# A two-layer mixer and expert network on one core: the shared expert is cut up and spread over two stages, the router's product is turned, and five expert weight buffers are held through both stages

## The chip, the cores and the metric

The kernel runs on one core of one Trainium2 chip. The metric is the device time of one execution in microseconds (us); it is the median of three runs. A profiled execution gives the trace from which the rows are read. Engines are named as the profile names them: PE (TensorE), DVE (VectorE), ACT (ScalarE), POOL (GpSimd) and SP (SyncE, which issues most transfers).

## The reference

Two layers work on 512 rows of x and 256 rows of ctx, 1024 wide, float32. Each layer mixes the rows by four kinds of attention, projects, and then runs a mixture of 64 experts with a shared expert beside them. Layer 1, the last, has only the 512 rows of x in its expert part. What matters here:

```
def _route(h, w_r, b_r):
    s = jax.nn.sigmoid(jnp.matmul(h, w_r, preferred_element_type=jnp.float32))
    sb = s + b_r.astype(jnp.float32)
    ...
    _, idx = lax.top_k(jnp.where(emask, sb, -jnp.inf), TOP_K)
    w = jnp.take_along_axis(s, idx, axis=1)
    w = w / jnp.sum(w, axis=-1, keepdims=True) * ROUTED_SCALE
    return idx, w

def _swiglu(x, wg, wu, wd):
    return (jax.nn.silu(x @ wg) * (x @ wu)) @ wd

def _moe(h, w_r, b_r, wg, wu, wd, swg, swu, swd):
    idx, wts = _route(h, w_r, b_r)
    return _moe_routed(h, idx, wts, wg, wu, wd) + _swiglu(h, swg, swu, swd)
```

Each row goes to 8 of 64 experts. An expert's hidden width is 256, the shared expert's too, so each of them has 2 MB of gate and up weights and 1 MB of down weights.

## The kernel before

Every layer is a sequence of stages, each a block in which five engines run their own programs and at whose end all wait for each other: the mixing stages, `route` (the router stage), `experts` (the expert stage) and `ffn_residual`. Rows are held in tiles of 128; layer 0 has six tiles (nt = 6), layer 1 four.

**route.** DVE makes the normalised rows H tile by tile (L1170, L1172); SP stores each to DRAM (L1035), and H has two buffers, so the third tile waits for the store of the first. PE turns them (L1076), ACT and DVE copy the turned rows to h2T. Then PE makes the router's logits (L1083) with the turned rows as the stationary operand and the router's 64 columns as the moving one: eight products of 64 columns for each tile. ACT takes the exponential (L1141), and a chain of small DVE operations (L1183 to L1223) picks the eight experts of each row (sel, L1218) and their weights (wts). Meanwhile PE makes the shared expert's gate and up products (L1090) in units of 16 products, one for each half of the hidden width and each piece of rows: in layer 0 two units over 512 rows and two over 256, in layer 1 two over 512. ACT's Silu (L1145) and a DVE product (L1228) follow each unit. PE then counts the rows of each expert (L1098), DVE works out blocks (L1231 to L1234), PE makes slots (L1115 to L1121), DVE makes the table that steers the expert stage (L1245 to L1271), and PE turns it (L1127). The down products of the shared expert (L1107, four for each tile) lie between these, two tiles at a time; ACT and DVE copy the sums to Ysh and SP stores them (L1051). The stage ends when all of these have landed.

SP's queue in route: two rows of the modulation (ab), the router's weights, the stores of H with the three loads of the shared expert among them, the weights of expert 0 (`load_expert`), zero rows, the routing weights, and the stores of Ysh. Only expert 0 has its buffer then; those of experts 1 to 4 are made in the expert stage, where the tiles of route have been given back.

**experts.** SP first issues the loads of experts 1 to 4, 3 MB each. DVE reads table entries, marks the slots of the first three passes (L1575, L1580) one after another; PE makes each pass's list of tokens (L1438); DVE turns it into an index (L1586 to L1591); POOL gathers the rows (L1384). PE turns the gathered rows (L1443) and the loop begins: for each pass of 128 slots (two half blocks of 64, each of one expert) gate and up products (L1463, 16 of them), the turning of the next rows, the down products of the pass before (L1472), the turning of the hidden units (L1450) and a list. SP refills a buffer when the last pass that needs it has had its products.

The lists, in PE's program before:

```
for b in range(AHEAD):
    if b:
        pe.wait_ge(index, b)
    pe.wait_ge(listed, b + 1)
    token_list()
pe.wait_ge(gathered[0], 16)
turn_rows(0)
```

Of the kernel before, what the change touches and what calls it, by code (L numbers as in the profile page):

```python
# [27 lines left out]
P = 128  # L28
# [26 lines left out]
NB = 5  # L55
NTHR = NROW // HB
# [34 lines left out]
def build(nc, t, stop=None):  # L91

    ctx = ExitStack()
    with ctx:
# [34 lines left out]
        for l in range(DEPTH):  # L129
# [11 lines left out]
            with ExitStack() as ffn:  # L141
                gm = sb(f"gm{l}", [P, nt, E], scope=ffn)
                table = sb(f"table{l}", [1, TAB_W], I32, scope=ffn)
                ex = ExpertBuffers(sb, ffn, l)
                route(env, l, nt, gm, table, ex)
                if stop == ("route", l):
                    break
                experts(env, l, nt, gm, table, ex)
# [7 lines left out]
class ExpertBuffers:  # L156
# [3 lines left out]
    def __init__(self, sb, scope, l):  # L160
        self.wgu = [sb(f"wgu0_{l}", [P, KD, 2 * FD], scope=scope)]
        self.wd = [sb(f"wd0_{l}", [P, 2, D], scope=scope)]
        self.X = [sb(f"X{j}_{l}", [P, HROW], scope=scope) for j in range(2)]
        self.Y = [sb(f"Y{j}_{l}", [P, D], scope=scope) for j in range(2)]

# [238 lines left out]
def mixer(v, l, g, nt, hT, wg, o_tok):  # L404
# [17 lines left out]
    s_bias, s_band, s_wup = S("bias_loaded"), S("bias_masked"), S("w_kv_up_loaded")  # L422
# [558 lines left out]
def route(v, l, nt, gm, table, ex):  # L981
# [7 lines left out]
    pieces = [(0, 512)] + ([(512, 768)] if nt == NT else [])  # L989
    work = [(f, a, b) for a, b in pieces for f in range(2)]  # L990
    s_row, s_rw, s_sw = S("ffn_rows_loaded"), S("router_loaded"), S("shared_loaded")
# [3 lines left out]
    s_lg, s_ex, s_wt, s_ws = S("products"), S("logits_exp"), S("weights_ready"), S("weights_stored")  # L995
    s_clear, s_zero = S("cleared"), S("second_rows_zeroed")
    s_gu, s_si, s_g = S("shared_gate_up"), S("shared_silu"), S("shared_hidden")
    s_dn, s_ya, s_yd = S("shared_down"), S("shared_by_act"), S("shared_by_dve")
    s_ys = [S("shared_stored0"), S("shared_stored1")]
    s_sel, s_cnt, s_nb, s_slot, s_tab, s_tt = S("chosen"), S("counted"), S("blocks_counted"), S("slots"), S("table_columns"), S("table_turned")  # L1000
    counts = []
    with ExitStack() as scope:
# [3 lines left out]
        ab = sb("ab", [P, 2, streams, D])  # L1006
        rw = sb("rw", [P, KD, E])
        sgu = sb("sgu", [P, KD, 2, FD])
        sd = sb("sd", [P, 2, D])
        H = sb("H", [P, 2, D])  # L1010
        hT = sb("h2T", [P, KD, NTOK])
        junk = sb("rjunk", [P, D])
        ss = sb("rss", [P, 3, NT])
        SGx = sb("SGx", [P, 2, 512])
        G = sb("G", [P, 2, NTOK])
        Y = sb("Ysh", [P, 2, D])
        exps, sc, sbv, cand, mr, w = (sb(n, [P, nt, E]) for n in ("ex", "sc", "sbv", "cand", "mr", "wts"))
# [826 lines left out]
```

## Time and profile before

| | us |
|---|---|
| median of 3 runs | 3040.35 (3038.57 to 3040.62) |
| profiled execution | 3041.88 |
| its span, first to last instruction | 3040.0 |
| PE busy | 2679.9 (88%) |
| DVE busy | 1127.6 (37%) |
| ACT busy | 573.9 (19%) |
| POOL busy | 388.8 (13%) |
| mean granted clock of PE | 0.938 |

The span is the profiled execution's own; 1.9 us of its time lie outside. In the timeline each line is a run of equal instructions: start, length, engine, line of the kernel, operation, output and inputs, count, and in brackets the idle time before it with what ended it. A float32 product that multiplies is two records in the trace, so x32 at L1463 are the 16 products of a pass; a turning of rows is one record.

### The profile page before, as it was taken

To read this page: it belongs to the slowest core of one execution; us is meant where nothing else is said; L and a number is where in the kernel's file an instruction comes from. 1 tells how busy PE (TensorE), PEld (TensorE's weight loads), DVE (VectorE), ACT (ScalarE), POOL (GpSimd) and SP (SyncE) were. 2 spreads that over 40 slices of the span, in tenths; PEclk is the share of its full clock that TensorE was granted. 3 is DMA by queue.
4 is the path that set the end of the run, shared out by engine and by line. 5 is a ranking of instruction groups with operands and counts; after the bars stand their busy time and mean duration, and the time that the engine had idled before them with its cause. 6 is when DMAs were issued, how large, how long until landed. Compare 5 with 4: busy or idle time off the path is not lost. (4 is left out here: it accounts for less than half of the span.)

```text
span 3040.0 us, 44462 instructions
## 1 busy us (share of the span) xinstructions
PE 2679.9 (88%) x13497; PEld 1377.5 (45%) x13498; DVE 1127.6 (37%) x3287; ACT 573.9 (19%) x1306; POOL 388.8 (13%) x312
## 2 busy tenths in 40 slices
PE   6998989896879999999996588989976999899994
PEld 3576565644423333333332376666642333333331
DVE  3444361623333333333332643451432332233223
ACT  2223241311011111111111331331210111111111
POOL 1000001001012222222221200001010122122121
PEclk8999999996989999999998798999978999999997
DMA  6120303015187998999993402202144899998983
GB/s 269 42 87 29 111 15 137 1 42 190 52 338 244 367 321 289 329 320 333 329 364 92 174 1 87 84 36 88 36 149 200 329 395 393 383 401 284 377 325 104
DMA packets 109106, 619.26 MB, mean 204 GB/s; under 512 B 22864, under 2 KB 27216, under 8 KB 69328
## 3 DMA queue, kind: packets, MB, share of 16 engines
q1 hardware_dynamic: 75312, 530.30, 44.2%
q0 software_dynamic: 33696, 87.63, 11.8%
q8 instruction: 64, 1.05, 0.1%
q14 instruction: 34, 0.28, 0.0%
HBM read 578.84 MB, written 77.99 MB: 216 GB/s over the span
## 5 line engine op out<-in xcount | busy, mean ns | idle before, releaser
L1463 PE MATMUL ps<-wgu,xT 128*64 128x512 f32 x3584 | 814.8, 608 | 42.0 <-DMA wgu<-in_exp_gu 32.3
L1463 PEld LDWEIGHTS ps<-wgu,xT 128*64 128x64 f32 x3584 | 255.6, 139 | 506.4 <-issue 493.8
L1472 PE MATMUL ps<-wd,hiddenT 128*64 128x512 f32 x1824 | 420.1, 603 | 13.0 <-issue 12.6
L537 PE MATMUL ps<-w_in,hT 128*128 128x512 f32 (+5 forms) x1152 | 373.3, 483 | 14.7 <-PEq L487 3.7
L1394 POOL DMA_INDIRECT ffn_rows<-Y,six x114 | 182.5, 1601 | 1125.8 <-issue 683.0
L1620 DVE TENSOR_TENSOR hidden<-silu,ps 128x256 f32<-128x256 f32 x112 | 47.2, 421 | 711.2 <-ACT silu L1560 711.2
L537 PEld LDWEIGHTS ps<-w_in,hT 128*128 128x128 f32 x1152 | 219.1, 197 | 158.2 <-issue 138.6
L1472 PEld LDWEIGHTS ps<-wd,hiddenT 128*64 128x64 f32 x1824 | 124.0, 137 | 228.8 <-issue 228.8
L1560 ACT ACTIVATE silu<-ps 128x256 f32<-128x256 f32 x112 | 43.0, 384 | 805.7 <-PE ps L1463 805.7
L1614 DVE TENSOR_SCALAR Y<-ps,wc 128x512 f32<-128x512 f32 x114 | 85.6, 751 | 201.5 <-PE ps L1472 201.5
L1555 ACT ACTIVATE Y<-ps,wc 128x512 f32<-128x512 f32 x114 | 78.3, 687 | 419.4 <-PE ps L1472 419.4
L1443 PEld LDWEIGHTS ps<-cst,X 128*128 128x128 f32 x912 | 99.2, 142 | 118.4 <-issue 73.9
L1443 PE MATMUL ps<-cst,X 128*128 128x128 f32 x912 | 126.5, 282 | 26.4 <-DMA X<-h_rows,gix 23.7
L921 PE MATMUL ps<-w_in,oT 128*128 128x512 f32 x320 | 138.7, 592 | 0.0
L1384 POOL DMA_INDIRECT X<-h_rows,gix x118 | 121.7, 1032 | 72.9 <-issue 35.0
L1580 DVE TENSOR_TENSOR mark<-csth,cur 128x384 f16<-128x384 f16 (+1 forms) x236 | 107.7, 498 | 4.0
L921 PEld LDWEIGHTS ps<-w_in,oT 128*128 128x128 f32 x320 | 60.2, 190 | 72.7 <-issue 72.7
L1595 DVE COPY xT<-ps 128x512 f32<-128x512 f32 x114 | 78.9, 692 | 30.5 <-PE ps L1443 25.4
L1548 ACT COPY xT<-ps 128x512 f32<-128x512 f32 x114 | 66.7, 585 | 77.1 <-PE ps L1443 71.1
L1090 PE MATMUL ps<-h2T,sgu 128*128 128x512 f32 (+1 forms) x192 | 72.7, 541 | 0.0
L368 PE MATMUL ps<-cst,xn 128*128 128x128 f32 x96 | 16.1, 329 | 56.4 <-DVE xn L338 54.0
L1450 PEld LDWEIGHTS ps<-cst,hidden 128*128 128x128 f32 x224 | 22.6, 140 | 90.9 <-issue 90.9
(461 smaller groups left out, 2884.9 us busy)
## 6 DMA issues: line engine op xcount, KB each, us to landing
wgu<-in_exp_gu SPq DMA_DIRECT2D x128, 2048.0 KB, 13.5
wd<-in_exp_d SPq DMA_DIRECT2D x128, 1024.0 KB, 13.1
ada_start<-in_ada_w SPq DMA_DIRECT2D x8, 1024.0 KB, 8.5
w_in<-in_w_in SPq DMA_DIRECT2D x4, 2048.0 KB, 10.6
w_in<-in_w_out SPq DMA_DIRECT2D x4, 2048.0 KB, 12.5
aw_0A<-in_ada_w SPq DMA_DIRECT2D x6, 1024.0 KB, 4.9
aw_0B<-in_ada_w SPq DMA_DIRECT2D x6, 1024.0 KB, 4.9
aw_0C<-in_ada_w SPq DMA_DIRECT2D x6, 1024.0 KB, 4.8
```

Source lines behind the costliest of these rows:

```text
L537: last = pe.matmul(pp[i % 2][:, at:at + c1 - c0], hT[:, k, i * P:(i + 1) * P], wg[g % 2][:, k, c0:c1], start=(k == 0), stop=(k == KD - 1))
L921: last = pe.matmul(ps[:, 2 * (i % 2) + n, :], oT[:, i % 2, k, :], w[n][:, k, 0:512], start=(k == 0), stop=(k == KD - 1))
L1090: last = pe.matmul(ps[:, 1 + 2 * (n % 3) + h, 0:b - a], sgu[:, k, h, f * P:(f + 1) * P], hT[:, k, a:b], start=(k == 0), stop=(k == KD - 1))
L1384: pool.indirect_dma_start(out=X[j][:, :], out_offset=None, in_=v.h2_dram, in_offset=bass.IndirectOffsetOnAxis(ap=gix[j][:, 0:1], axis=0), ...
L1394: pool.indirect_dma_start(out=v.acc_dram, out_offset=bass.IndirectOffsetOnAxis(ap=six[j][:, 0:1], axis=0), in_=Y[j][:, :], in_offset=None, ...
L1443: last = pe.transpose(ps[:, 3 + k // 4, k % 4 * P:(k % 4 + 1) * P], X[j][:, k * P:(k + 1) * P], v.ident)
L1463: last = pe.matmul(ps[h * HB:(h + 1) * HB, 0, :], xT[:, k, h * HB:(h + 1) * HB], wgu[w[h]][:, k, :], start=(k == 0), stop=(k == KD - 1))
L1472: last = pe.matmul(ps[h * HB:(h + 1) * HB, 1 + c, :], G[:, f, h * HB:(h + 1) * HB], wd[w[h]][:, f, c * 512:(c + 1) * 512], start=(f == 0), ...
L1555: act.activation(Y[j][:, 0:512], ps[:, 1, :], ACT.Copy, scale=wc[j][:, 0:1]).then_inc(y_act, 1)
L1580: last = dve.tensor_tensor(mark[:, :, h * HB:(h + 1) * HB], iota, cur[:, :, h:h + 1].broadcast_to([P, nt, HB]), ALU.is_equal)
L1595: dve.tensor_copy(xT[:, 4:8, :].rearrange("p k c -> p (k c)"), ps[:, 4, :]).then_inc(x_dve, 1)
L1614: dve.tensor_scalar(Y[j][:, 512:D], ps[:, 2, :], wc[j][:, 0:1], None, ALU.mult).then_inc(y_dve, 1)
```

## The change

Three things are changed together.

1. **Buffers.** All five expert weight buffers are made before route and kept through both stages. The shared expert's weights are put in buffer 3, the turned rows in buffer 4 (512 rows in its gate and up part, 256 in its down part), the modulation rows and H in buffer 2. The shared expert's weights are laid out by the host as an expert's are, and come in two transfers in place of three; the first is issued before the stores of H. Route loads experts 0, 1 and 2; the expert stage loads 3 and 4, when the shared expert has left those buffers.
2. **The logits are turned.** The router's weights are the stationary operand, 512 or 256 rows the moving one; ACT copies the 64-row result, and PE turns it back to rows, tile by tile.
3. **The shared expert is split.** In route stand only the first two units of gate and up products (the 512 rows), cut into parts that lie among the routing steps. In layer 0 the two units over 256 rows, and in both layers all down products, stand in the expert stage among the first three lists and before the first rows are turned. PE enters the loop when ACT and DVE have copied the last sums; POOL enters it when the stores have landed.

Some signals share a semaphore now (`extra_weights_loaded`); that orders nothing anew.

```diff
+SHARED, TURNED, EARLY = 3, 4, 2
...
+    def down_products(self, pe, i):
+        self.hidden.wait(pe, len(self.work))
+        self.by_act.wait(pe, i - 1)
+        self.by_dve.wait(pe, i - 1)
+        for n in range(2):
+            for f in range(2):
+                last = pe.matmul(self.v.ps[:, self.bank(i) + n, :], self.ex.G[:, f, i * P:(i + 1) * P], self.down[:, f, n * 512:(n + 1) * 512],
+                                 start=(f == 0), stop=(f == 1))
+        last.then_inc(self.summed.sem, 1)
...
+    def dve_rows(self, dve, i):
+        self.summed.wait(dve, i + 1)
+        self.stored[i % 2].wait(dve, 16 * (i // 2))
+        dve.tensor_copy(self.ex.Ysh[:, i % 2, 512:D], self.v.ps[:, self.bank(i) + 1, :]).then_inc(self.by_dve.sem, 1)
...
+                sp.dma_start(ex.wgu[SHARED].rearrange("p k n -> p (k n)"), v.t["sh_gu"][l]).then_inc(shared.loaded.sem, 16)
                 for i in range(nt):
...
-                load_expert(v, sp, l, 0, ex)
+                for e in range(EARLY):
+                    load_expert(v, sp, l, e, ex)
+                for j in range(2):
+                    s_st[j].wait(sp, 16 * (nt // 2))
+                s_t.wait(sp, nt)
+                load_expert(v, sp, l, EARLY, ex)
...
-                for i in range(nt):
+                for q, (a, b) in enumerate(shared.pieces):
                     for k in range(KD):
-                        last = pe.matmul(ps[:, 0, i * E:(i + 1) * E], hT[:, k, i * P:(i + 1) * P], rw[:, k, :], start=(k == 0), stop=(k == KD - 1))
-                last.then_inc(s_lg.sem, 1)
...
+                        last = pe.matmul(ps[0:E, 5 * q, 0:b - a], rw[:, k, :], shared.rows[q][:, k, 0:b - a], start=(k == 0), stop=(k == KD - 1))
+                    last.then_inc(s_lg.sem, 1)
+                shared.loaded.wait(pe, 32)
+                shared.gate_up_products(pe, 0, 0, 0, 3)
+
+                s_lc.wait(pe, len(shared.pieces))
+                for i in range(nt):
+                    last = pe.transpose(ps[:, 7, i * E:(i + 1) * E], lgT[:, i * P:(i + 1) * P], v.cst[0:E, C_ID:C_ID + E])
+                last.then_inc(s_lt.sem, 1)
+                shared.gate_up_products(pe, 0, 0, 3, KD)
+                shared.gate_up_products(pe, 0, 1)
+                half = KD if nt == NT else 4
+                shared.gate_up_products(pe, 1, 0, 0, half)
...
-                for e in range(1, NB):
-                    load_expert(v, sp, l, e, ex)
+                shared.gate_up.wait(sp, len(shared.work))
+                for e in (SHARED, TURNED):
+                    sp.dma_start(wgu[e][:, :, :].rearrange("p k n -> p (k n)"), v.t["exp_gu"][l, e]).then_inc(w_gu[e], 16)
+                sp.dma_start(wd[TURNED][:, :, :].rearrange("p k n -> p (k n)"), v.t["exp_d"][l, TURNED]).then_inc(w_d[TURNED], 16)
+                for i in range(nt):
+                    shared.store(sp, i)
+                shared.summed.wait(sp, nt)
+                sp.dma_start(wd[SHARED][:, :, :].rearrange("p k n -> p (k n)"), v.t["exp_d"][l, SHARED]).then_inc(w_d[SHARED], 16)
...
-                for b in range(AHEAD):
+                def first_list(b):
                     if b:
                         pe.wait_ge(index, b)
                     pe.wait_ge(listed, b + 1)
                     token_list()
+
+                if nt == NT:
+                    shared.gate_up_products(pe, 2, 0)
+                    shared.gate_up_products(pe, 2, 1)
+                    first_list(0)
+                    shared.gate_up_products(pe, 3, 0)
+                    first_list(1)
+                    shared.gate_up_products(pe, 3, 1)
+                    first_list(2)
+                    for i in range(nt):
+                        shared.down_products(pe, i)
+                else:
+                    shared.down_products(pe, 0)
+                    first_list(0)
+                    shared.down_products(pe, 1)
+                    first_list(1)
+                    first_list(2)
+                    shared.down_products(pe, 2)
+                    shared.down_products(pe, 3)
                 pe.wait_ge(gathered[0], 16)
                 turn_rows(0)
...
+                e = [entries(b) for b in range(2)]
+                mark_slots(0, e[0], 2)
+                if nt == NT:
+                    shared.hidden_units(dve, 2)
+                else:
+                    shared.dve_rows(dve, 0)
+                dve.wait_ge(indexed, 1)
+                make_index(0, 0, 3)
+                mark_slots(1, e[1], 6)
+                if nt == NT:
+                    shared.hidden_units(dve, 3)
+                dve.wait_ge(indexed, 2)
+                make_index(1, 1, 7)
+                e.append(entries(2))
+                mark_slots(2, e[2], 10)
+                for i in range(0 if nt == NT else 1, nt):
+                    shared.dve_rows(dve, i)
+                dve.wait_ge(indexed, 3)
+                dve.wait_ge(gathered[0], 16)
+                make_index(2, 0, 11)
```

PE's order in route of layer 0 before, from the turning of the rows on (names: rw are the router's weights, sgu the shared gate and up weights, sd its down weights, G its hidden units; here a product is one instruction):

```order
L1076 MATMUL ps<-cst,H_0 128x128 x48
L1083 MATMUL ps<-rw_0,h2T_0 128x64 x48
L1090 MATMUL ps<-h2T_0,sgu_0 128x512 x32
L1090 MATMUL ps<-h2T_0,sgu_0 128x256 x32
L1098 MATMUL ps<-csth,sel_0 64x1 x6
L1107 MATMUL ps<-sd_0,G_0 128x512 x8
L1115 MATMUL ps<-csth,nbb_0 128x64
```

and of the change (wgu4 and wd4 hold the turned rows, wgu3 the shared gate and up weights, wd3 its down weights):

```order
L1151 MATMUL ps<-cst,wd2_0 128x128 x48
L1158 MATMUL ps<-wgu4_0,rw_0 64x512 x8
L1158 MATMUL ps<-wd4_0,rw_0 64x256 x8
L203 MATMUL ps<-wgu4_0,wgu3_0 128x512 x3
L1165 MATMUL ps<-cst,Ysh_0 128x64 x6
L203 MATMUL ps<-wgu4_0,wgu3_0 128x512 x21
L1176 MATMUL ps<-csth,sel_0 64x1 x6
L203 MATMUL ps<-wgu4_0,wgu3_0 128x512 x3
L1184 MATMUL ps<-csth,nbb_0 128x64
```

The 48 logit products became 16 wider ones and six turnings; 32 products of 512 columns stand before and after the count, and the 32 of 256 columns and the down products are gone from the stage.

PE's order at the start of layer 0's expert stage, of the change (mark are the slots of a list; before, three lists stand there alone):

```order
L1488 UNCONDITIONAL_BRANCH
L203 MATMUL ps<-wd4_0,wgu3_0 128x256 x16
L1493 MATMUL ps<-csth,mark_0 128x2 x6
L203 MATMUL ps<-wd4_0,wgu3_0 128x256 x8
L1493 MATMUL ps<-csth,mark_0 128x2 x6
L203 MATMUL ps<-wd4_0,wgu3_0 128x256 x8
L1493 MATMUL ps<-csth,mark_0 128x2 x6
L228 MATMUL ps<-wd3_0,G_0 128x512 x24
L1498 MATMUL ps<-cst,X0_0 128x128 x8
```

All 24 down products stand behind the third list, ahead of the turning of the first gathered rows.

SP's queue from the last stores of H on, layer 0, of the change (wd2 holds H; exp_gu and exp_d are experts' weights):

```order
L1116 DMA h2_rows<-wd2_0 128x1024 x4
L256 DMA wgu0_0<-in_exp_gu 128x4096
L257 DMA wd0_0<-in_exp_d 128x2048
L256 DMA wgu1_0<-in_exp_gu 128x4096
L257 DMA wd1_0<-in_exp_d 128x2048
L256 DMA wgu2_0<-in_exp_gu 128x4096
L257 DMA wd2_0<-in_exp_d 128x2048
L1127 DMA ffn_rows<-Y0_0 128x1024 x5
L1129 DMA h2_rows<-wts_0 128x6x64
L1107 UNCONDITIONAL_BRANCH
L1395 UNCONDITIONAL_BRANCH
L1412 DMA wgu3_0<-in_exp_gu 128x4096
...
L245 DMA ffn_rows<-Ysh_0 128x1024 x6
```

Six of the transfers that stood behind the stage's end, or were the first of the next, stand ahead of the zero rows and the routing weights now, and the stores of the shared rows stand behind three expert loads.

## Rows read from the trace of the kernel before

**Rows 1.** The page: busy time, share of the span and instructions by engine

```profile
PE 2679.9 (88%) x13497; PEld 1377.5 (45%) x13498; DVE 1127.6 (37%) x3287; ACT 573.9 (19%) x1306; POOL 388.8 (13%) x312
```

**Rows 2.** Timeline of PE, layer 0: route, then the expert stage's start

```profile
740.08 20.71 PE L1083 MATMUL ps<-rw,h2T 128*128 128x64 f32 x96 [0.83 <-ACT h2T L1139]
760.59 43.17 PE L1090 MATMUL ps<-h2T,sgu 128*128 128x512 f32 x128
...
820.89 0.82 PE L1127 MATMUL ps<-cst,tb 128*1 128x128 f32 x6
821.63 7.13 PE L1107 MATMUL ps<-sd,G 128*128 128x512 f32 x16
...
841.78 0.30 PE L1438 MATMUL ps<-csth,mark 128*128 128x2 f16 x6 [2.18 <-DVE mark L1580]
...
851.58 1.97 PE L1443 MATMUL ps<-cst,X 128*128 128x128 f32 x8 [6.99 <-DMA X<-h_rows,gix]
854.70 9.46 PE L1463 MATMUL ps<-wgu,xT 128*64 128x512 f32 x32 [1.15 <-DVE xT L1595]
...
887.05 7.09 PE L1463 MATMUL ps<-wgu,xT 128*64 128x512 f32 x32
```

**Rows 3.** The same view, layer 1

```profile
2258.69 13.89 PE L1083 MATMUL ps<-rw,h2T 128*128 128x64 f32 x64 [0.83 <-ACT h2T L1139]
...
2345.43 9.90 PE L1463 MATMUL ps<-wgu,xT 128*64 128x512 f32 x32 [1.38 <-DVE xT L1595]
...
2380.59 7.09 PE L1463 MATMUL ps<-wgu,xT 128*64 128x512 f32 x32
```

**Rows 4.** Timeline of DVE, layer 0

```profile
761.36 0.36 DVE L1183 TENSOR_SCALAR ex<-ex 128x384 f32<-128x384 f32 x1 [21.38 <-ACT ex L1141]
...
774.21 0.36 DVE L1218 TENSOR_SCALAR sel<-mr 128x384 f16<-128x384 f32 x1
...
813.93 0.56 DVE L1245 SCALAR_TENSOR_TENSOR gm<-ps,mr 128x384 f32<-128x384 f32 x1 [1.38 <-PE ps L1121]
...
823.18 0.14 DVE L1280 CAST table<-tb 1x1 int32<-1x1 f32 x1
...
837.44 0.23 DVE L1575 TENSOR_SCALAR cur<-gm,cst 128x6 f32 x1 [4.18 <-issue]
```

**Rows 5.** Timeline of SP's queue: the first load of each expert stage

```profile
832.78 0.33 SPq L169 DMA_DIRECT2D wgu<-in_exp_gu  x1
...
2323.66 0.34 SPq L169 DMA_DIRECT2D wgu<-in_exp_gu  x1
```

**Rows 6.** Windows: stretch, length, busy time of engines, granted PE clock, DMA share, GB/s

```profile
740.00:745.00 5.00, 4.92 (x23) 4.95 (x24) 0.00 (x0) 0.00 (x0) 0.00 (x0) 0.50 0.93 362
...
760.00:765.00 5.00, 5.00 (x11) 2.54 (x11) 3.54 (x4) 1.77 (x2) 0.00 (x0) 0.61 0.01 3
...
1500.00:1600.00 100.00, 99.40 (x526) 37.61 (x522) 34.99 (x112) 14.49 (x32) 21.09 (x17) 1.00 1.00 357
...
2500.00:2550.00 50.00, 47.43 (x240) 18.08 (x238) 15.05 (x50) 6.91 (x15) 9.57 (x8) 0.97 1.02 397
```

**Rows 7.** DMA issues: KB each, median us to landing

```profile
ffn_rows<-Ysh SPq DMA_DIRECT2D x10, 512.0 KB, 2.6
...
ffn_rows<-Y SPq DMA_DIRECT2D x8, 512.0 KB, 13.5
```

**Rows 8.** The same view of 832 to 872 us alone: totals, then three issues

```profile
DMA packets 1826, 15.79 MB, mean 395 GB/s; under 512 B 316, under 2 KB 316, under 8 KB 707
...
wgu<-in_exp_gu SPq DMA_DIRECT2D x5, 2048.0 KB, 16.9
...
X<-h_rows,gix POOLq DMA_INDIRECT x3, 11.7
```

**Rows 9.** Who waited for the stores of L1035, and what L1463 waited for (us, times)

```profile
DVE H L1170: 6.2, 5
...
DMA wgu<-in_exp_gu: 42.9, 14
```

More of the change, by code:

```diff
@@ L1099, in _ @@
                 last.then_inc(s_cnt.sem, 1)
-                def down(i):
-                    s_g.wait(pe, len(work))
-                    s_ya.wait(pe, i - 1)
-                    s_yd.wait(pe, i - 1)
-                    for n in range(2):
-                        for f in range(2):
-                            last = pe.matmul(ps[:, 1 + 2 * (i % 2) + n, :], G[:, f, i * P:(i + 1) * P], sd[:, f, n * 512:(n + 1) * 512],
-                                             start=(f == 0), stop=(f == 1))
-                    last.then_inc(s_dn.sem, 1)
-                down(0)
-                down(1)
+                if half < KD:
+                    shared.gate_up_products(pe, 1, 0, half, KD)
+                else:
+                    shared.gate_up_products(pe, 1, 1, 0, 3)
                 s_nb.wait(pe, 1)
@@ L1122, in _ @@
                 last.then_inc(s_slot.sem, 1)
-                down(2)
-                down(3)
+                shared.gate_up_products(pe, 1, 1, 0 if half < KD else 3, KD)
                 s_tab.wait(pe, 1)
@@ L1128, in _ @@
                 last.then_inc(s_tt.sem, 1)
-                for i in range(4, nt):
-                    down(i)
             @block.scalar
@@ L1224, in _ @@
                                          op0=ALU.mult, op1=ALU.mult).then_inc(s_wt.sem, 1)
-                for n, (f, a, b) in enumerate(work):
-                    s_si.wait(dve, n + 1)
-                    dve.tensor_tensor(G[:, f, a:b], SGx[:, n % 2, 0:b - a], ps[:, 2 + 2 * (n % 3), 0:b - a], ALU.mult).then_inc(s_g.sem, 1)
+                shared.hidden_units(dve, 0)
                 s_cnt.wait(dve, 1)
@@ L1420, in _ @@
                 gather(0)
+                for j in range(2):
+                    shared.stored[j].wait(pool, 8 * nt)
                 loop(pool, body)
@@ L1525, in _ @@
                 _, first = words(-1)
+                shared.by_act.wait(pe, nt)
+                shared.by_dve.wait(pe, nt)
                 pe.wait_ge(hidden, CREDIT)
@@ L1564, in body @@
                     act.copy(G[:, 0, :], ps[:, 6, 0:P]).then_inc(g_act, 1)
+                for n in range(shared.in_route, len(shared.work)):
+                    shared.silu_gate(act, n)
+                for i in range(nt):
+                    shared.act_rows(act, i)
                 x_half(0)
@@ L1654, in _ @@
                 y_half(last, 1)
+    shared.over()
 def ffn_residual(v, l, nt):
```

179 lines of the change are left out of this document (95 added, 84 removed).

## The prediction

> **What bounds the kernel now.** I read first the page's busy times: PE is busy 88% of the span [rows 1], so only idle time of PE, its half clock, or its work in a form that costs less can be won. Then the timeline of PE around the two stages that the diff touches, in both layers. In layer 0, 146.97 us pass from the first logit product (740.08) to the first product of the third pass (887.05) [rows 2]; in layer 1, 121.90 us (2258.69 to 2380.59) [rows 3]. I work out these two stretches anew. The reader is to see three kinds of loss in them: logit products of only 64 columns (20.71 us for 48); a hole in PE from the last down products (821.63 + 7.13 = 828.76) to the first pass (854.70), 25.9 us with little but lists in it; and slow first passes. At the steady 12.1 us of a pass (100 us of a window hold the same count of 526 records, 64 a pass with its turning and lists, while PE is 99.4% busy [rows 6]) two passes are 24.25 us; they took 32.35 in layer 0 (887.05 - 854.70) and 35.16 in layer 1 [rows 2, 3].
>
> The windows say what comes behind the third pass. Layer 0's loop is PE's (99.4%), with the DMA engines full as well (1.00); layer 1's is partly the DMA's (397 GB/s, share 1.02, PE 95%) [rows 6], with 42.9 us of waits for expert weights [rows 9]. By the third pass of layer 1 the first five experts have long been in their buffers in both kernels, so the stream starts there from the same state. I take both loops as shifted, not shortened.
>
> **Unit costs.** One float32 product of 512 columns at full clock: 43.17 us for 32 of them and 32 of half the width, less 1.6 for the slow beginning (clock 0.61 in 760 to 765 us [rows 6]), over 48, is 0.86 us. A unit is 13.8 us over 512 rows, 6.9 over 256; four down products are 3.44 (7.13 for eight [rows 2]).
>
> **Before the logits.** The shared gate and up load is issued ahead of the first store of H, in whole rows, and the two later loads become one. DVE waits 6.2 us in all for stores of H [rows 9], mostly those behind these loads. I take 2.2 us off in layer 0 and 2.4 in layer 1; bounds 0 and 3.1 each.
>
> **Route, layer 0.** In order on PE:
> - Logits: 8 x 0.86 + 8 x 0.43 = 10.3, plus 1.7 because the clock stands at 0.50 when they start [rows 6] and the gate and up products ran some 3 us before it rose: 12.0 (bounds 10.3, and 20.6 at half clock throughout).
> - Three products that hide ACT's copy: 2.6. Six turnings of 64 columns, which no row shows; between 0.14 us each (those of L1443 take 1.97 for eight at half clock [rows 2], 0.14 at full) and 0.25: 0.9.
> - 21 products, 18.0. DVE's chain from exponential to chosen experts is 13.2 us (761.36 to 774.57 [rows 4]) plus 0.6 for ACT, so it hides under them with 4 us over. Count 0.35.
> - Three products 2.6, over DVE's four block operations (about 1 us). Slots 2.15.
> - DVE's tables, 6.9 us (813.93 to 820.89 [rows 2, 4]), over the five last products (4.3). Turning 0.8, table copies 1.5 (to 823.3 [rows 4]), stage change 0.3.
>
> Together 48.2 us. The next stage's first load stands at 832.78 [rows 5] now, 92.7 us behind the first logit product. The transfers end earlier: experts 0 to 2, zero rows and weights are some 12 MB from about 3 us before the logits on; at 362 GB/s [rows 6] that is 34 us, done with 14 us to spare. This cover is what makes the early loads free; without it each MB more costs 2.8 us.
>
> **Expert stage, layer 0.** The third unit, 6.9, hides the table reads (4.18 us for six [rows 4], four now) and the first marks. List 0.3, half a unit 3.45, list 0.3, half a unit 3.45. Then PE waits: Silu and hidden units (an estimate of 0.9), index (0.7), two table reads (1.4) and the marks (1.6) stand in a row; lists stand 2.5 us apart when only marks and index lie between [rows 2]. That makes 4.6, and DVE reads late because the fourth unit's product is ahead of it. List 0.4, half clock after this gap 1.7, down products 6 x 3.44 = 20.6, turning 1.1, copies 1.2. Together 44.2 us to the first pass, against 21.9 (832.78 to 854.70 [rows 2, 5]). What is queued behind the down products is the whole pass loop. The first store of shared rows is issued at about 25.7 us and loads 3 and 4 (issued at 14.6, 5.2 MB, at 395 GB/s [rows 8] 13 us) are over at 28, so a store is back before its buffer is wanted, 6.9 us later.
>
> Two passes 24.25, with all weights there. Layer 0: 48.2 + 44.2 + 24.25 = 116.6 against 146.97, -30.4; with the 2.2, **-32.6**.
>
> **Layer 1.** Route: logits 8.6, three products 2.6, four turnings 0.7, 17 products 14.6 (the chain, shorter, is under them), count 0.3, four products 3.4, slots 1.4, eight products 6.9 (over DVE's tables), then Silu, hidden units, table copies and change 3.1: 41.6. Expert stage: list work and the down products share PE; DVE's third mark ends at about 11.6, then two times 3.44, turning and copies: 21.1, against 21.8 (2323.66 to 2345.43 [rows 3, 5]). Two passes 24.25. Sum 86.95 against 121.90, -35.0; with the 2.4, **-37.4**.
>
> All: -70.0. Against the profiled execution, 3041.9, that is 2971.9; its time lies 1.5 us above the median of the runs, so the forecast is 2970.3, say **2970 us**.
>
> **Two rules beside the rows.** Turned logits use 64 of the array's columns. At L1463, where two halves of 64 columns alternate, 16 products of 512 columns take 7.09 us, 0.44 each [rows 2], half of the 0.86 that I charge. The Trainium skill (TensorE: Matmul & The Clock Gate, section Part 3: Packing small matmuls) says that products on different parts of the array run together and that the rest of the array idles otherwise. All logit products write the same 64 partitions, so I keep 0.86; were they to overlap as at L1463, logits would be 5.2 and 3.4 us shorter and the sum -78.6.
>
> A store of 0.5 MB lands after 2.6 us alone and after 13.5 behind 3 MB of loads [rows 7]. The Trainium skill (DMA: Bandwidth & Descriptors, section Queues, rings and completion order) has it that descriptors of one queue are taken in order on each DMA engine. By that, loads 3 and 4 now hold up the shared rows' stores; that is rival C.
>
> **Rivals.**
> - A, half clock (chance 0.12). The clock stays at 1.2 GHz through the logits, as it did through 20 us of them before [rows 6]. Then they cost 20.6 and 13.7 us, +8.6 and +5.1: 2984 us. Against it: wide products raised it at once at 760.
> - B, DMA lead in layer 1 (0.10). Experts 1 and 2 come 6 MB early, and half of the 42.9 us of waits [rows 9] goes as well: 2949 us. Against it: the buffers are full in both kernels before the third pass.
> - C, stores behind loads (0.10). Gate and up loads took 16.9 us to land in that place [rows 8] and gathers 11.7. If the third shared row of layer 1 waits until 18 us and the chain of two-deep buffers adds a landing of 2.6, and the same lag in layer 0 stretches from 28 to 33, the loss is 5 in each layer: 2980 us.
> - D, slower (0.02). The first loop has both PE and DMA full [rows 6]. If its placement in memory or the stream's order made weights late in every pass, the wait would come back 114 times; from 0.62 us a pass on (70/114) the change loses. At 0.8 us it would be 91 us, 3061 in all. Nothing moves in the loop itself, and no row shows such a wait in layer 0.
> - E, the change doesn't reach its end (0.04). Early loads hold the routing weights' store beyond the table, so that the stage ends with the transfers: that needs a rate under 260 GB/s in place of 362; at 200 GB/s the 12 and 11 MB take 60 and 55 us, about 10 us too long in each layer: 2990 us.
>
> **How the numbers follow.** The forecast has 0.62. Its own range, by the bounds of H (0 to 6.2 for both), turnings, clock and table reads, is 2961 to 2980. A lies above at 2984, B below at 2949, with 2 in 10 to be left out: **2954 to 2988**. Two measurements tell 0.2% (6 us) apart; faster by more than that 0.97, the same 0.01, slower 0.02.
>
> **What would show it.** Logits about 12.0 and 8.6 us; 48 and 42 us from the first logit product to the next stage's first load; the first pass 44 and 21 us behind that; third pass 24 us after the first; the loops' lengths from there as before. Wrong would be: PE waiting for chosen experts in layer 0, stores of shared rows holding ACT or DVE, a first pass that waits for weights, or a layer 1 loop that is shorter or longer than before.

## The result and the profile after

The changed kernel took 2996.88 us (median of 4 runs, 2994.59 to 3000.57); the kernel before, on the same chip, 3040.48 (4 runs, 3038.57 to 3042.16). The ratio is 0.9858, 95% interval 0.9841 to 0.9875: 43.6 us less. The forecast was 2970 with a range of 2954 to 2988, so the time lies above the range. The direction was right, and 43.6 us of the forecast 70 came.

The profiled execution took 2995.02 us (span 2993.2), 1.9 below its median; that of the kernel before lay 1.4 above its own, so the two spans differ by 46.8. Timeline of PE after, layer 0, the same places as [rows 2] (columns as there: start, length, engine, line, operation, operands, count, idle time before it):

```profile
740.32 9.24 PE L1158 MATMUL ps<-wgu,rw 128*64 128x512 f32 x16 [0.83 <-ACT wd L1205]
749.40 3.62 PE L1158 MATMUL ps<-wd,rw 128*64 128x256 f32 x16
...
789.44 8.66 PE L203 MATMUL ps<-wd,wgu 128*128 128x256 f32 x32 [1.98 <-PEq L1107]
...
801.78 3.70 PE L203 MATMUL ps<-wd,wgu 128*128 128x256 f32 x16
809.88 0.30 PE L1493 MATMUL ps<-csth,mark 128*128 128x2 f16 x6 [4.39 <-DVE mark L1660]
810.04 22.41 PE L228 MATMUL ps<-wd,G 128*128 128x512 f32 x48
832.29 1.04 PE L1498 MATMUL ps<-cst,X 128*128 128x128 f32 x8
834.87 7.09 PE L1518 MATMUL ps<-wgu,xT 128*64 128x512 f32 x32 [1.54 <-DVE xT L1675]
...
849.82 8.78 PE L1518 MATMUL ps<-wgu,xT 128*64 128x512 f32 x32 [2.76 <-issue]
...
864.41 7.09 PE L1518 MATMUL ps<-wgu,xT 128*64 128x512 f32 x32
```

Layer 1, beside [rows 3]:

```profile
2236.38 8.73 PE L1158 MATMUL ps<-wgu,rw 128*64 128x512 f32 x16 [0.83 <-ACT wgu L1205]
...
2278.35 3.67 PE L228 MATMUL ps<-wd,G 128*128 128x512 f32 x8 [2.46 <-PEq L1107]
...
2290.20 0.24 PE L1493 MATMUL ps<-csth,mark 128*128 128x2 f16 x4 [3.38 <-DVE mark L1660]
2290.35 8.80 PE L228 MATMUL ps<-wd,G 128*128 128x512 f32 x16
2298.99 1.04 PE L1498 MATMUL ps<-cst,X 128*128 128x128 f32 x8
2303.18 7.09 PE L1518 MATMUL ps<-wgu,xT 128*64 128x512 f32 x32 [3.16 <-DVE xT L1675]
...
2324.59 9.02 PE L1518 MATMUL ps<-wgu,xT 128*64 128x512 f32 x32 [9.26 <-issue]
...
2338.59 7.09 PE L1518 MATMUL ps<-wgu,xT 128*64 128x512 f32 x32
```

The hole of 25.9 us before the first pass of layer 0 is closed, the logits are short, and the first pass runs at full clock (7.09 us, where it took 9.46 and 9.90). What stayed is the bracket in front of each second pass: PE stands idle and waits for nothing that the profile shows ("issue"), 2.76 us in layer 0 and 9.26 in layer 1. The kernel before had such idle time too, 3.31 us in layer 0 and 5.6 in three pieces in layer 1:

```profile
872.57 8.78 PE L1463 MATMUL ps<-wgu,xT 128*64 128x512 f32 x32 [3.31 <-issue]
...
2363.20 4.07 PE L1463 MATMUL ps<-wgu,xT 128*64 128x512 f32 x17 [2.81 <-issue]
2368.30 3.65 PE L1463 MATMUL ps<-wgu,xT 128*64 128x512 f32 x15 [1.03 <-issue]
2373.70 1.09 PE L1443 MATMUL ps<-cst,X 128*128 128x128 f32 x8 [1.75 <-issue]
```

Held against the working of the forecast (us):

| stretch | before | forecast | after | missing |
| --- | --- | --- | --- | --- |
| L0: first logit product to stage end | | 48.2 | 49.1 | 0.9 |
| L0: stage end to first pass | 21.9 | 44.2 | 45.4 | 1.2 |
| L0: two passes | 32.4 | 24.25 | 29.5 | 5.3 |
| L1: first logit product to stage end | | 41.6 | 42.0 | 0.4 |
| L1: stage end to first pass | 21.8 | 21.1 | 24.8 | 3.7 |
| L1: two passes | 35.2 | 24.25 | 35.4 | 11.2 |
| rows' stage start to first logit product, both | 54.6 | 50.0 | 54.1 | 4.1 |
| L1: third pass to the end | 659.4 | 659.4 | 654.6 | -4.8 |

"Stage end" is the start of the next stage's first product after (789.44, 2278.35), and its first load before. These terms make 22.0; the start of the stage in layer 0 lies 1.0 later (709.26 against 708.24), which makes 23 of the 23.2 by which the two spans fall short of the forecast 70.

### The profile page after: what moved, and what is told of

Same layout as the page of the kernel before. It is cut to its first block and busy times, and to the rows that moved or that the text cites. A ratio compares the mean times of both kernels' runs of the same rounds, so it can differ in the third digit from the quotient of the medians.

```text
span 2993.2 us, 44262 instructions
## 1 busy us (share of the span) xinstructions
PE 2667.0 (89%) x13395; PEld 1353.2 (45%) x13396; DVE 1127.2 (38%) x3287; ACT 576.0 (19%) x1309; POOL 389.7 (13%) x312
## 3 DMA queue, kind: packets, MB, share of 16 engines
q8 instruction: 64, 1.05, 0.1%
## 5 line engine op out<-in xcount | busy, mean ns | idle before, releaser
L1527 PE MATMUL ps<-wd,hiddenT 128*64 128x512 f32 x1824 | 418.3, 600 | 11.3 <-issue 10.3
L1624 ACT COPY xT<-ps 128x512 f32<-128x512 f32 x114 | 66.8, 586 | 24.8 <-PE ps L1498 18.9
L1151 PE MATMUL ps<-cst,wd 128*128 128x128 f32 x80 | 19.7, 428 | 42.4 <-DVE wd L1235 42.4
## 6 DMA issues: line engine op xcount, KB each, us to landing
w_in<-in_w_out SPq DMA_DIRECT2D x4, 2048.0 KB, 12.6
```

Source lines behind the costliest of these rows:

```text
L1527: last = pe.matmul(ps[h * HB:(h + 1) * HB, 1 + c, :], G[:, f, h * HB:(h + 1) * HB], wd[w[h]][:, f, c * 512:(c + 1) * 512], start=(f == 0), ...
L1624: act.copy(xT[:, 0:4, :].rearrange("p k c -> p (k c)"), ps[:, 3, :]).then_inc(x_act, 1)
```

## The experiments

All kernels below load the two words that steer a pass with a bounds check, which the changed kernel leaves out; so they are compared with the first one, e0_checked, not with the changed kernel. Differences between medians are given in us; e0_checked to e3_plain_logits, e4_late_loads to e7_mixed, and the last three were measured on three different chips, where the kernel before took 3042.23, 3039.33 and 3046.41 us. For the idle time ahead of the second pass there were three theories. **P**: PE's program is fetched through the DMA engines when the loop's code is entered, and the weight refills, which start at just that moment, hold up the fetch. **W**: it is a wait for weights in disguise. **N**: a fixed cost of entering the loop. "Passes" below are the two from the start of the first pass to that of the third.

**e0_checked**, the changed kernel with that check:

```diff
                         table[0:1, bass.ds(i * 2 + (T_PASS + 2), 2)], engines=[mybir.EngineType.PE], min_val=0, max_val=2 * NB * VAR,
-                        skip_runtime_bounds_check_because="route makes the words from clamped experts and buffers")
+                        )
```

> The changed kernel with one thing more: PE's two words of each pass are checked against their bounds when they are loaded. It is the base that the other edits are compared with. Two assertions a pass cost little: I expect 2995 to 3003 us, the gap before the second pass of layer 1 between 5 and 10 us, that of layer 0 near 3 us. If the gap is an accident of one execution it will be gone here.

3004.82 us (4 runs), ratio 0.9876 [0.9858, 0.9893]; run again later as f0_checked, 0.9866 [0.9844, 0.9888]. Passes 30.7 in layer 0 and 35.2 in layer 1. Its idle time ahead of the second pass is 3.10 us in layer 0 and 5.39 in layer 1. In layer 1 that is not the whole: another 3.23 us stand ahead of the first pass's turning of hidden units, where the changed kernel has none.

```profile
2329.63 0.43 PE L1505 MATMUL ps<-cst,hidden 128*128 128x128 f32 x2 [3.23 <-issue]
...
2335.53 9.39 PE L1518 MATMUL ps<-wgu,xT 128*64 128x512 f32 x32 [5.39 <-issue]
```

The sum of the two is 8.6 us, near the 9.26 of the changed kernel, so e0_checked serves as base. Every later kernel with the early refill in layer 1 but e3_plain_logits shows the same two pieces, 8.1 to 9.3 us together.

**e1_late_refill**: SP waits for the second pass's products before the first refill.

```diff
                 sp.wait_ge(gate_up, free_after(NB) + CREDIT)
+                sp.wait_ge(gate_up, 2 + CREDIT)
```

> e0, and SP issues the first refill (gate and up weights of expert 5) only when the second pass has had its gate and up products. Theory P (PE waits for its own program, whose transfer runs among the 4 MB of refills): the 9.3 us gap before layer 1's second pass falls to 3 or less, the 2.8 us gap of layer 0 to 2 or less; total within 8 us of e0, since layer 1's stream of weights starts some 20 us later. Theory W (PE waits there for weights that come late): the gaps stay or grow by 10 us and more. Rival N (the gap has nothing to do with traffic): the gaps stay as in e0 within 1 us.

3000.53 us, 0.9865 [0.9849, 0.9882]. By its total it can't be told from e0_checked, whose interval overlaps; the trace tells them apart. Passes 25.5 and 28.6 against 30.7 and 35.2: the idle time ahead of the second pass is gone in layer 0, and in layer 1 it is 2.72 in one piece, with no weight, buffer or product changed. W falls, and N for all but these 2.72. From the third pass of layer 1 to the end it took 663.1 us against 655.0 in e0_checked. The same stretch took 654.6 to 661.7 in the kernels with an early refill, so what the late stream gave back is 1 to 8 us, and one trace does not say which.

The DMA view says what moved in the two cases. First the changed kernel from 842 to 865 us, then e1_late_refill from 840 to 848 (40 slices of the window; the digit is the DMA engines' busy share in tenths; then queues with their packets, MB and share):

```profile
DMA  0993998999950002027861100000105949899997
...
q1 hardware_dynamic: 260, 4.00, 46.8%
q0 software_dynamic: 288, 0.45, 6.8%
q8 instruction: 4, 0.07, 1.2%
```

```profile
DMA  0300000000000000020000000000000030000000
...
q8 instruction: 3, 0.05, 2.4%
```

In the second the three marks are the three instruction packets of 16 KB and nothing else, about 3.1 us apart. In the first, four such packets share the engines with 4 MB of weights. By the pages of the kernels before and after, 64 instruction packets (1.05 MB) pass in q8 and 34 (0.28 MB) in q14 over the whole execution.

The traces have the time of every packet, and they tie the idle time to those of q8, the queue of 16 KB instruction packets (us):

| kernel, layer | packet starts | has landed | PE's next product | behind the landing |
| --- | --- | --- | --- | --- |
| before, 1 | 2365.78 | 2366.81 | 2368.30 | 1.49 |
| changed, 0 | 847.42 | 848.37 | 849.82 | 1.45 |
| changed, 1 | 2322.06 | 2323.06 | 2324.59 | 1.53 |
| e0_checked, 1 | 2327.14 | 2328.11 | 2329.63 | 1.52 |
| e0_checked, 1 | 2332.99 | 2334.00 | 2335.53 | 1.53 |
| e1_late_refill, 1 | 2316.57 | 2317.79 | 2319.30 | 1.51 |

The thirteen traces of this document have, in layer 1, 24 "issue" times of 0.3 us and more ahead of the first turning of hidden units or at the second pass's products; 22 of them end 1.49 to 1.56 us behind the landing of a q8 packet, the other two 2.1 behind. In layer 0 the time ahead of the second pass ends 1.45 to 1.74 us behind one, in every trace that has such a time. Such a constant lag, whatever the length of the wait, is what P asks for. The packets' spacing gives the length. In layer 0 of e1_late_refill they start 3.0 to 3.2 us apart; in layer 1 of the changed kernel, among the refills, 8.0 and 6.5 (2307.56, 2315.57, 2322.06). The last one there lands 7 us behind the start of the second pass (2331.61), and none follows in the next 40 us.

**e2_act_stores**: the shared rows are stored from ACT's queue.

```diff
                 for i in range(nt):
-                    shared.store(sp, i)
...
                     shared.act_rows(act, i)
+                    shared.store(act, i)
```

> e0, with the stores of the shared expert's rows issued from ACT's own queue in place of SP's, where they stand behind 5 MB of loads. Theory Q (queue order holds them): in layer 1 the first store lands in 3 to 7 us in place of 15, DVE no longer waits 8.7 us for it, the first pass starts 21 to 22 us into the stage in place of 24.8: 3 us less, 1 less in layer 0, 4 us in all. Rival (the DMA engines' load as such holds the store, whichever queue it is in): landing stays over 10 us and the stage's start as it is.

3002.25 us, 0.9869 [0.9851, 0.9887]. Against e0_checked the totals can't be told apart. From the table's turning to the first pass of layer 1 it took 26.94 us against 28.0: 1.1 gained, not 3. The first store of layer 1, DMA view of the moment of its issue, e0_checked and then here (KB each, us to landing):

```profile
ffn_rows<-Ysh SPq DMA_DIRECT2D x1, 512.0 KB, 15.8
```

```profile
ffn_rows<-Ysh ACTq DMA_DIRECT2D x1, 512.0 KB, 11.3
```

In e5_stores_first below, with no load ahead of it, the same store lands after 2.6 us. So of the 13.2 us on top, the order in the queue is 4.5, the smaller part; the load on the same 16 engines holds a store up on another queue too. The median of the four stores, 6.4 us in e0_checked and 8.0 here, shows none of this, since the last two stores (2.7 and 3.0 us; 4.4 and 7.5) weigh in it as much as the first two (15.8 and 9.9; 11.3 and 8.5). DVE's wait for a store fell from 8.82 us in e0_checked to 2.96, and a wait of 5.08 for the down products took its place, which start at half clock behind the wait for the third list (8.80 us for eight, 7.13 at full clock).

**e3_plain_logits**: the logits as before, with 64 moving columns, and nothing turned back; the rest as in e0_checked.

```diff
-                for q, (a, b) in enumerate(shared.pieces):
+                for i in range(nt):
                     for k in range(KD):
-                        last = pe.matmul(ps[0:E, 5 * q, 0:b - a], rw[:, k, :], shared.rows[q][:, k, 0:b - a], ...)
+                        last = pe.matmul(ps[:, 7, i * E:(i + 1) * E], shared.turned(k, k + 1, i)..., rw[:, k, :], ...)
```

> e0, with the logits made as before (turned rows stationary, the router's 64 columns moving; no copies and no turning back). PE's logit work is 20.7 and 13.9 us in place of 13.4 and 9.2 (turnings included). By my steps PE bounds route, so the stage gets 7.3 and 4.7 us longer: +12 us on e0. If DVE's chain bounds route instead, the exponential comes 5 and 3 us later only: +8. If the turned form gains nothing elsewhere hidden: 0.

3016.39 us, 0.9919 [0.9902, 0.9937], 11.6 above e0_checked. From the first logit product to the table's turning 55.81 and 44.77 us, against 46.48 and 38.75: the turned logits are worth 9.3 and 6.0. This term of the forecast held. The two stretches add up to more than the 11.6 us; part of the rest is in the two passes of layer 1, 32.2 us here against 35.2, where the idle time is cut up otherwise (3.31, 1.91 and 0.27 us).

**e4_late_loads**: experts 1 and 2 are loaded at the start of the expert stage.

```diff
-                for e in range(EARLY):
-                    load_expert(v, sp, l, e, ex)
+                load_expert(v, sp, l, 0, ex)
...
-                load_expert(v, sp, l, EARLY, ex)
...
+                for e in (1, 2):
+                    load_expert(v, sp, l, e, ex)
                 shared.gate_up.wait(sp, len(shared.work))
```

> Experts 1 and 2 (6.3 MB) are loaded at the start of the expert stage and not in the route stage; all else as in e0_checked. My theory (early loads are worth their cover, and where loads stand ahead of the shared rows' stores the first pass waits for a store): in layer 0 the stage starts 20 us ahead of the loads of experts 3 and 4, so 6.3 MB fit in between and nothing changes (within 1 us from table turning to first pass). In layer 1 the 11.5 MB stand in one piece from the start of the stage, at some 370 GB/s 31 us, and the stores behind them: table turning to first pass 28 us in e0_checked, 36 to 38 here; sum e0_checked + 8. Rival (the early loads cost in the route stage as much as they save): logits to table turning falls by 1 or more in both layers and the sum is e0_checked +- 3. Rival that the gap ahead of the second pass is the weights' of expert 1 or 2: it grows by several us here in both layers.

3023.14 us, 0.9943 [0.9926, 0.9961]: 18 above e0_checked, where 8 was expected. Layer 0 is unchanged (48.9 us from table turning to first pass, 48.1 in e0_checked), as my theory had it. In layer 1 it is 42.3 against 28.0. Timeline of DVE, then of PE, layer 1:

```profile
2298.38 0.68 DVE L240 COPY Ysh<-ps 128x512 f32<-128x512 f32 x1
2322.12 0.69 DVE L240 COPY Ysh<-ps 128x512 f32<-128x512 f32 x1 [23.05 <-DMA ffn_rows<-Ysh]
```

```profile
2307.38 1.04 PE L1498 MATMUL ps<-cst,X 128*128 128x128 f32 x8
2326.03 4.34 PE L1518 MATMUL ps<-wgu,xT 128*64 128x512 f32 x10 [17.62 <-DVE xT L1674]
```

The copy of a shared row waits 23.05 us for a store behind 11.5 MB of loads (30.0 us to its landing), and xT stands behind that copy on DVE. The changed kernel shows the same wait at 8.67 us, behind 5.2 MB:

```profile
2289.97 0.68 DVE L240 COPY Ysh<-ps 128x512 f32<-128x512 f32 x1
2299.32 0.69 DVE L240 COPY Ysh<-ps 128x512 f32<-128x512 f32 x1 [8.67 <-DMA ffn_rows<-Ysh]
```

The idle time ahead of the second pass is unchanged (3.26 and 5.30), once more against W.

**e5_stores_first**: the loads of experts 3 and 4 go behind the first pass's products (all but the down weights of expert 3, which stood behind the stores already).

```diff
-                for e in (SHARED, TURNED):
-                    ...
                 for i in range(nt):
                     shared.store(sp, i)
...
+                sp.wait_ge(gate_up, 1 + CREDIT)
+                for e in (SHARED, TURNED):
+                    ...
                 sp.wait_ge(gate_up, free_after(NB) + CREDIT)
```

> The loads of experts 3 and 4 (5.2 MB) are taken from ahead of the shared rows' stores and issued behind the first pass's gate and up products, ahead of the first refill. Theory P (the idle time ahead of the second pass is PE's program being fetched through the DMA engines among weight traffic, so that it grows with what stands in the engines at that moment): the idle time ahead of the second pass, 3.1 us in layer 0 and 5.4 in layer 1 in e0_checked, grows to 6 to 12 in both. Rival N (it is a fixed cost of entering the loop): unchanged. For the stores: with nothing ahead of them the first pass of layer 1 comes 25 us behind the table turning (28 in e0_checked; 25 and not 23, since the down products at half clock bound it then). Sum by P: e0_checked + 4 to + 12; by N: e0_checked - 3.

3011.88 us, 0.9903 [0.9887, 0.992]: within P's sum, but for another reason than the one written. The idle time ahead of the second pass did not grow: 3.32 and 5.42 against 3.10 and 5.39. P as written, that it grows with what stands in the engines, missed here, and by this figure alone N would have been right; N falls by e1_late_refill. In layer 0 the delay came later instead, inside the second pass (3.89 us of idle time ahead of its turnings, 1.56 in e0_checked, and half clock behind; the third pass at 872.37 is 19.5 us behind the second, against 15.4):

```profile
852.90 8.78 PE L1519 MATMUL ps<-wgu,xT 128*64 128x512 f32 x32 [3.32 <-issue]
865.57 1.09 PE L1499 MATMUL ps<-cst,X 128*128 128x128 f32 x8 [3.89 <-issue]
866.59 5.35 PE L1528 MATMUL ps<-wd,hiddenT 128*64 128x512 f32 x16
```

The q8 packets of layer 0 start 4.7 to 6.0 us apart here, from 844.31 to 866.88. In e0_checked the first two are 6.3 apart, the next 3.1. So what counts is whether the engines are busy when the code is fetched, and for how long they stay so; not how much stands in the queue. The Trainium skill (DMA: Bandwidth & Descriptors, section Queues, rings and completion order) says that each DMA engine goes round-robin over the queue rows that have work, a packet at a time. By that a fetch on its own row waits for a turn, whatever the depth of q1; e5_stores_first agrees (5.42 against 5.39 with 5.2 MB more in q1), and so does e2_act_stores in part, whose first store on q10 still took 11.3 us. As for the stores, with nothing ahead of them they landed in 2.6 us, DVE waited for none, and still the first pass of layer 1 came 27.1 us behind the table's turning, not 25, and only 0.9 earlier than in e0_checked. DVE waited for the down products in their place:

```profile
2309.08 0.69 DVE L240 COPY Ysh<-ps 128x512 f32<-128x512 f32 x1 [5.09 <-PE ps L228]
```

**e6_no_split**: all shared work is back in route, in one piece behind the table's turning (units 2 and 3, then all down products, with their copies and stores); PE's lists stand alone.

```diff
                 last.then_inc(s_tt.sem, 1)
+                for n in range(2, len(shared.work)):
+                    for h in range(2):
+                        shared.gate_up_products(pe, n, h)
+                for i in range(nt):
+                    shared.down_products(pe, i)
...
-                if nt == NT:
-                    shared.gate_up_products(pe, 2, 0)
...
+                for b in range(3):
+                    first_list(b)
```

> All work of the shared expert is back in the route stage, in one piece behind the table's turning; turned logits, whole-row loads, five buffers and early loads as in e0_checked. What is undone is the sharing of the expert stage's lists and first gather with shared work. My theory (the split hides lists and gather under products): layer 0: the lists stand alone again, 11.5 us with the gather and turning behind them, of which e0_checked shows some 3; layer 1 the same less the time that it waited for stores: + 8 in layer 0 and + 5 to + 7 in layer 1, e0_checked + 14. Rival (the saving of the change comes from logits and buffers alone, and the split gives back what it takes, by the stores and by half clock): e0_checked + 0 to + 5.

3029.53 us (5 runs), 0.9965 [0.9951, 0.9979]: 25 above e0_checked, where 14 was expected. Table turning to first pass 59.0 against 48.1, and 37.4 against 28.0. PE, layer 0:

```profile
834.05 0.32 PE L1504 MATMUL ps<-csth,mark 128*128 128x2 f16 x6 [7.07 <-DVE mark L1650]
836.55 0.30 PE L1504 MATMUL ps<-csth,mark 128*128 128x2 f16 x6 [2.18 <-DVE mark L1650]
840.50 0.30 PE L1504 MATMUL ps<-csth,mark 128*128 128x2 f16 x6 [3.65 <-DVE mark L1650]
846.00 1.97 PE L1509 MATMUL ps<-cst,X 128*128 128x128 f32 x8 [5.20 <-DMA X<-h_rows,gix]
849.34 9.58 PE L1529 MATMUL ps<-wgu,xT 128*64 128x512 f32 x32 [1.37 <-DVE xT L1665]
```

The brackets, 18.1 us in the first four, and the half clock behind them (1.97 in place of 1.04, 9.58 in place of 7.09) are most of what the split hides. By medians it is the largest single part of the change.

**e7_mixed**: e1_late_refill in layer 0 alone, e2_act_stores in layer 1 alone.

```diff
                 sp.wait_ge(gate_up, free_after(NB) + CREDIT)
+                if nt == NT:
+                    sp.wait_ge(gate_up, 2 + CREDIT)
```

> e1_late_refill in layer 0 alone (first refill behind the second pass's gate and up products) and e2_act_stores in layer 1 alone (shared rows stored from ACT's queue). By theory P and the earlier two runs: layer 0's two passes 25.5 us in place of 30.7 and no loss later, since layer 0's loop is PE's own; layer 1 as in e2: first pass 1 us earlier, its loop keeps its early refill. Sum e0_checked - 6. Rival (what layer 0 gains is lost in its loop, since weights come later from there on): e0_checked - 1, and third pass of layer 0 to logits of layer 1 longer by 4 or more.

3000.31 us, 0.9862 [0.9846, 0.9879]. Passes 26.1 in layer 0 (idle time 0.21); from the third pass of layer 0 to layer 1's logits 1379.0 against 1377.7. That is 4.5 below e0_checked, where 6 was expected, and the intervals overlap; so three more kernels were run together:

> e0_checked again, as the partner of the next two on one chip: 3005 +- 3. If the earlier difference of 0.0014 in the ratio between it and e7_mixed is real, it stands 4 us above f1_mixed here as well.

> e7_mixed again. By theory P f0_checked - 4 (by the two profiles: layer 0's two passes 26.1 us against 30.7); if the refill's traffic has nothing to do with the idle time ahead of the second pass, the same as f0_checked and passes in layer 0 of 30 us.

**f2_gate_both**:

```diff
                 if nt == NT:
                     sp.wait_ge(gate_up, 2 + CREDIT)
+                else:
+                    sp.wait_ge(indexed, 4)
```

> f1_mixed, and in layer 1 the first refill waits for the first list inside the loop, some 10 us later than in f1_mixed and some 10 us earlier than in e1_late_refill. Theory P: the idle times before the first list are gone (two passes of layer 1 at 29 to 32 us against 36), while a later stream costs at most 4 in the loop behind (e1_late_refill lost 8): f1_mixed - 1 to - 5. Rival (layer 1's loop is bound by the stream from its first refill on, so that every us of delay there is paid in full): two passes shorter by 5, loop longer by 10, f1_mixed + 5.

| kernel | median us (runs) | ratio, interval | passes L0 | passes L1 | third pass of L1 to end |
| --- | --- | --- | --- | --- | --- |
| f0_checked | 3003.25 (4) | 0.9866 [0.9844, 0.9888] | 30.9 | 37.5 | 656.0 |
| f1_mixed | 2999.33 (5) | 0.9853 [0.9837, 0.9869] | 26.0 | 35.8 | 657.7 |
| f2_gate_both | 2993.87 (5) | 0.9832 [0.9816, 0.9848] | 25.7 | 28.7 | 657.9 |

Timeline of PE in f2_gate_both, both second passes:

```profile
850.68 7.09 PE L1523 MATMUL ps<-wgu,xT 128*64 128x512 f32 x32 [0.25 <-issue]
...
2320.36 7.09 PE L1523 MATMUL ps<-wgu,xT 128*64 128x512 f32 x32 [2.56 <-issue]
```

f1_mixed lies 3.9 us below f0_checked, as expected, but their runs overlap. f2_gate_both lies 9.4 us below f0_checked, and no run of the one reaches into those of the other (2991.77 to 2998.02; 3000.46 to 3011.4), though the intervals of their ratios touch. The loop behind shows no cost of the wait (657.9 against 657.7 in f1_mixed); the rival that every us of delay is paid in full falls. It is also the fastest kernel here by median, bounds check and all: 0.9832 against 0.9858 of the changed kernel, whose intervals overlap and which was measured on another occasion. That it beats the change is likely, not shown.

## Why the prediction was wrong

- **Two passes at 24.25 us each layer** is the step that failed, 16.5 of the 23.2 us that are missing between the two spans. I took the steady pass and the count of 526 records, and wrote "with all weights there", as if weights were all that a second pass needs. [Rows 2, 3] had 32.35 and 35.16 us for it, and I put that excess down to the old state of the buffers without looking for what ended the idle time; its brackets in the kernel before read "issue" as well. It had two parts. The first pass's half clock did go (9.46 and 9.90 us became 7.09). The wait for PE's program stayed, 2.76 and 0.71 us in layer 0, and grew from 5.6 to 9.26 in layer 1, each with half clock behind it (8.78 and 9.02 in place of 7.09). So in layer 1 the time did not change at all (35.16, now 35.41). Holding back the refill alone takes 5 to 9 us off each layer's pair. No rival named it.
- **Expert stage, layer 1** was mis-sized, 24.8 us for 21.1. I had charged 1.7 us for the slow start of the down products in layer 0 and nothing in layer 1. There the last two tiles' products took 8.80 us where I wrote twice 3.44, behind 3.38 us of idle time ahead of the third list, with a granted clock of 0.66 from 2290 to 2295: 1.9 us.
- **Rival C** (0.10) has only a part in this. DVE does wait 8.67 us for a store, but with that wait gone (e5_stores_first) or mostly gone (e2_act_stores) the first pass comes only 0.9 and 1.1 us earlier, since the down products end no sooner. Its 5 us a layer came in neither (expert stage of layer 0: 45.4 against 44.2). The landing was misjudged all the same: 15.7 us for the first store of layer 1 in place of 2.6. I had the queue's order as the cause; e2_act_stores shows that it is the smaller part.
- **H** was mis-sized: both layers together 0.5 us off, not 4.6. The gate and up load now stands in front of all of the stores; that this is why they still wait is not tested. In layer 0 DVE still waits 1.53 and 1.28 us for stores of H (3.8 before), and the rows ahead of H come 0.35 later (5.23 against 4.88); in layer 1 2.20 and 4.08, against 2.46 and 3.40. My bounds, 0 to 3.1 each, held layer 0's 0.8 and just missed layer 1, 0.2 slower.
- **Route** held: 49.1 and 42.0 for 48.2 and 41.6. Logits were 12.6 and 8.7 for 12.0 and 8.6, and e3_plain_logits confirms their worth. 256 columns on 64 of the array's columns took 3.62 us for eight products, as a half unit on all 128 does (3.70 at 801.78). What the Trainium skill (TensorE: Matmul & The Clock Gate, section Part 3: Packing small matmuls) says of products running together gave nothing here, where all write the same partitions; 0.86 was the right charge. Rival A did not come.
- **Expert stage, layer 0** held, 45.4 for 44.2. The wait ahead of the third list was 4.39 for 4.6, and the slow start of the down products (22.41 for 24 of them, 20.6 at full clock) 1.8 for 1.7.
- **Loops as shifted, not shortened**: right for layer 0 (from its third pass to the next rows' stage 1348.9 us before, 1349.0 after). From the third pass of layer 1 to the end it was 4.8 less. That stretch lies between 654.6 and 661.7 in all kernels whose refill is early, so the 4.8 may be no more than the spread of executions; its cause was not tested. No step of mine earned it, and without it the time would have lain further out: that is luck. Rival B (weights' waits halved) did not come: 42.6 us against 42.9.

The single parts, each undone alone on e0_checked: split 25, early loads 18, logits 12 us. By the ratios they are 27, 20 and 13. They add up to more than the 37 that e0_checked gained; a likely reason, not tested, is that undoing one exposes what another had hidden.

## What to carry to other kernels

When the trace says "issue" at the first entry of a loop, look at the DMA view of that moment: if instruction packets lie there among transfers, start the transfers one step later, just behind the entry, and check the loop behind for what the delay costs. Price a first pass by first passes in the trace, never by the steady one, unless you can name what made them slow. Behind a gap on PE look for half clock as well: in the two stretches of the changed kernel it cost 1.7 to 1.9 us behind four of the five gaps of 2.7 us and more, and nothing behind the one of 3.16. And a store that someone waits for costs its landing under load, even on a queue of its own; but ask what stands next behind that wait before you count the whole of it.

## What the runs showed of the hardware

- Parts of the program come in over the DMA engines while the kernel runs: packets of 16 KB in q8, 3.0 to 3.2 us apart with idle engines (layer 0 of e1_late_refill) and 6.5 and 8.0 apart among weight refills (layer 1 of the changed kernel), in the first passes of a loop. With the refills beside them PE stood idle 2.4 to 3.3 us ahead of the second pass in layer 0, and 8.1 to 9.3 in one or two pieces in layer 1 (5.5 and 5.6 in e3_plain_logits and the kernel before); with the refill held back 0 to 0.5 and 2.7 to 2.9.
- PE goes on 1.49 to 1.56 us behind the landing of such a packet in 22 of 24 cases in layer 1. No row names the engine that a packet is for; that these are PE's rests on this lag and on e1_late_refill.
- 5.2 MB more behind the same refill left that idle time as it was (5.42 against 5.39 us) and lengthened the next in layer 0.
- A 0.5 MB store landed in 2.6 us alone [rows 7], in 15.8 behind 5.2 MB of loads on its own queue, and in 11.3 beside the same loads from another.
